# One decoder layer on eight cores: norm scale moved out of the transposed x, position bias product in rounded parts, W_v loaded with the second queries by keys

## What was changed

x is turned with its norm alone, and `mod[:, 1]` is multiplied in later, when `qw` is split and into the weights of the forget gates. The turns use four PSUM banks where two were used. The bias is made in float32r, with high and low parts of `rel_bias` stacked in 97 rows, after all turns and no longer between them; it is added to the scores as two float32r products. The last two of the eight first w_ada units are loaded after the first W_q. VectorE's ada tiles are spread anew, W_v goes to other places and loads after the second `queries_by_keys`, the first part of W_o right behind it. W_k comes in halves of its columns, and `queries_by_keys` goes by column block k.

```diff
@@ sync
-            sp.wait_ge(qw_mm, 2 * PAIRS)
+            sp.wait_ge(qw_mm, 2 * KD)
             sp.dma_start(wv_diff[:, :, :], w_v[0]).then_inc(wv_loaded[0], 16)
-            sp.wait_ge(q_rows_mm, 2)
             sp.dma_start(wv_fox[:, :, :], w_v[1]).then_inc(wv_loaded[1], 16)
-
+            load_o(0)
             sp.wait_ge(scores_mm, PASSES)
...
@@ scalar
-                act.wait_ge(xt_mm, k + 1)
-                act.activation(xt_hi[:, k, :], ps[:, 2 + k % 2, :], ACT.Copy, scale=mod[:, 1, k:k + 1]).then_inc(xt_hi_done, 1)
-
+            act.wait_ge(gain_ready, 1)
+            for k in range(4):
+                keys_high(2 * k)
+                keys_high(2 * k + 1)
+                first_mods(k)
+            for k in range(4, KD - 1):
+                first_mods(k)
...
+                for k in range(KD):
+                    act.wait_ge(qw_mm, KD * g + k + 1)
+                    act.activation(qw_hi[:, k, :, :].rearrange("p b c -> p (b c)"), ps[:, qw_bank(k), :], ACT.Copy,
+                                   scale=mod[:, 1, k:k + 1]).then_inc(qw_hi_done, 1)
...
@@ vector
             dve.wait_ge(silu_row_ready, 1)
-            ada_tiles(2)
-            dve.wait_ge(wfl_hi_done, 1)
-            V.tensor_tensor(wfl_lo[:, :, :], wfl_sb[:, :, :], wfl_hi[:, :, :].bitcast(F32), ALU.subtract).then_inc(wfl_lo_done, 1)
-            for k in range(1, KD):
+            for k in range(KD):
                 ada_tiles(2)
-                xt_low(k - 1)
-            xt_low(KD - 1)
+                if k < 4:
+                    xt_low(2 * k)
+                    xt_low(2 * k + 1)
...
+            dve.wait_ge(bias_hi_done, 1)
+            V.tensor_tensor(bias_lo[:, :], ps[:, 6, :], bias_hi[:, :].bitcast(F32), ALU.subtract).then_inc(bias_lo_done, 1)
+            dve.wait_ge(mod1_ready, 2 * KD)
+            steps.after(V.tensor_tensor(wfl_gained[:, :, :], wfl_sb[:, :, :], mod[:, 1, :].unsqueeze(2).to_broadcast([P, KD, FOX_HEADS]), ALU.mult))
...
-            qw_low(1)
+            for k in range(KD):
+                qw_low(1, k)
+                if k % 2 == 1:
+                    ada_tiles(1)
...
-            ada_tiles(6)
+            ada_tiles(9)
             mod_out(2)
+            mod_out(3)
+            mod_out(4)
             for n in range(TT, PASSES):
                 probs_low(n)
-            ada_tiles(8)
-            mod_out(3)
+            ada_tiles(3)
...
@@ tensor
             for k in range(KD):
                 keys_turned(k)
-                if k < KD - 1:
-                    for r in range(2 * k + 2, 2 * k + 4):
-                        bias_rows(r)
+            pe.wait_ge(table_ready, 1)
+            pe.wait_ge(relb_rows_ready, 2 * N_DIFF)
+            for r in range(BLK):
+                done = mm(ps[:, 6, :], relb_rows[:, r, :], table_r[:, CORES * r:CORES * r + T], start=(r == 0), stop=(r == BLK - 1))
+            done.then_inc(bias_mm, 1)
...
-                    mm(dst, ident[:, :], bias[:, T - width:], start=True, stop=False, skip_group_check=True)
+                    mm(dst, ident_r[:, :], bias_hi[:, T - width:], start=True, stop=False, skip_group_check=True)
+                    mm(dst, ident_r[:, :], bias_lo[:, T - width:], start=False, stop=False, skip_group_check=True)
```

More of the change, by code:

```diff
@@ L42 @@
 FL_LOW_ROW = 32
+BIAS_LOW_ROW = 64
+BIAS_ROWS = BIAS_LOW_ROW + 33
 A_SLOTS, UV_SLOTS = 3, 11
@@ L74, in bucket_table @@
 def bucket_table(core):
-    table = np.zeros((N_BUCKETS + 1, BIAS_LEN), np.float32)
+    table = np.zeros((BIAS_ROWS, BIAS_LEN), np.float32)
     exact = N_BUCKETS // 2
@@ L86, in bucket_table @@
             table[min(large, N_BUCKETS - 1), m] = 1.0
+    table[BIAS_LOW_ROW:BIAS_LOW_ROW + N_BUCKETS] = table[0:N_BUCKETS]
     return table
@@ L158, in build_layer @@
         xo = sb("xo", [P, HALF])
-        q_t, mask, cum_rows, cum_heads, spread, probs, product, diag, gate2, x1_rows = region(
+        q_t, mask, cum_rows, cum_heads, spread, probs, product, diag, gate2, x1_rows, keys_sb = region(
             "turn", 14 * KB,
@@ L225, in sem @@
             return ctx.enter_context(nc.semaphore(name))
-        vec_loaded, wfl_loaded, keys_loaded, xo_loaded, lam_loaded = (sem(n) for n in ("vec_loaded", "wfl_loaded", "keys_loaded", "xo_loaded", "lam_loaded"))
-        relb_loaded, table_loaded, forget_loaded, mask_loaded, places_loaded = (sem(n) for n in ("relb_loaded", "table_loaded", "forget_loaded", "mask_loaded", "places_loaded"))
+        vec_loaded, keys_loaded, xo_loaded, lam_loaded = (sem(n) for n in ("vec_loaded", "keys_loaded", "xo_loaded", "lam_loaded"))
+        bias_loaded, forget_loaded, places_loaded = (sem(n) for n in ("bias_loaded", "forget_loaded", "places_loaded"))
         x_loaded = [sem(f"x_loaded{i}") for i in range(TT)]
@@ L290, in _, with load_ada @@
                 sp.dma_start(xr[:, kb, :], x_in[:, kb, :]).then_inc(x_loaded[kb], 16)
-            for a in range(ADA1):
+            def load_ada(a):
                 if a >= A_SLOTS:
@@ L294, in _, with load_q, load_k, load_o @@
                 sp.dma_start(a_raw[:, a % A_SLOTS, :], w_ada[a]).then_inc(a_loaded[a % A_SLOTS], 16)
-            for g in range(2):
+            def load_q(g):
                 for i in range(2):
                     sp.dma_start(wq_of[g][:, 4 * i:4 * i + 4, :], w_q[g, :, 4 * i:4 * i + 4, :]).then_inc(wq_loaded[g][i], 16)
+            def load_k(g):
                 for i in range(2):
-                    sp.dma_start(wk_of[g][:, 2 * i:2 * i + 2, :], w_k[g, :, 2 * i:2 * i + 2, :]).then_inc(wk_loaded[g][i], 16)
-            sp.wait_ge(qw_mm, 2 * PAIRS)
+                    cols = slice(i * HALF, (i + 1) * HALF)
+                    sp.dma_start(wk_of[g][:, :, cols], w_k[g, :, :, cols]).then_inc(wk_loaded[g][i], 16)
+            for a in range(ADA1 - 2):
+                load_ada(a)
+            load_q(0)
+            for a in range(ADA1 - 2, ADA1):
+                load_ada(a)
+            load_k(0)
+            load_q(1)
+            load_k(1)
+            def load_o(i):
+                sp.dma_start(wo_sb[:, 2 * i:2 * i + 2, :], w_o[:, 2 * i:2 * i + 2, :]).then_inc(wo_loaded[i], 16)
+            sp.wait_ge(qw_mm, 2 * KD)
             sp.dma_start(wv_diff[:, :, :], w_v[0]).then_inc(wv_loaded[0], 16)
-            sp.wait_ge(q_rows_mm, 2)
             sp.dma_start(wv_fox[:, :, :], w_v[1]).then_inc(wv_loaded[1], 16)
+            load_o(0)
             sp.wait_ge(scores_mm, PASSES)
-            for i in range(1, 4):
-                sp.dma_start(wo_sb[:, 2 * i:2 * i + 2, :], w_o[:, 2 * i:2 * i + 2, :]).then_inc(wo_loaded[i], 16)
+            load_o(2)
+            load_o(3)
+            sp.dma_start(w_pq0[:, :, :, :], w_pq[0]).then_inc(pq_loaded[0], 16)
             sp.wait_ge(g_mm, KD // 2)
-            sp.dma_start(wo_sb[:, 0:2, :], w_o[:, 0:2, :]).then_inc(wo_loaded[0], 16)
-            sp.dma_start(w_pq0[:, :, :, :], w_pq[0]).then_inc(pq_loaded[0], 16)
+            load_o(1)
+            sp.wait_ge(turned, PASSES)
+            sp.dma_start(keys_sb[:, :, :], keys).then_inc(keys_loaded, 16)
             sp.wait_ge(g_mm, KD // 2 + KD)
@@ L325, in _ @@
             steps = Steps(pool, pool_steps)
-            steps.count(nc.gpsimd.memset(relb[:, :], 1.0))
+            steps.after(nc.gpsimd.memset(relb[:, :], 0.0))
+            steps.after(nc.gpsimd.memset(relb[N_BUCKETS:N_BUCKETS + 1, :], 1.0))
             steps.count(nc.gpsimd.memset(ident[:, :], 0.0))
@@ L341, in _ @@
                            allow_small_or_imprecise_dtypes=True).then_inc(consts_ready, 1)
-            steps.after(nc.gpsimd.memset(relb_rows[:, :, :], 0.0))
+            steps.after(nc.gpsimd.memset(relb_rows[:, :, :].bitcast(F32), 0.0))
             nc.gpsimd.memset(wfl_hi_lo[:, :, :].bitcast(F32), 0.0).then_inc(wfl_clear, 1)
-            pool.wait_ge(relb_loaded, 16)
+            pool.wait_ge(bias_loaded, 48)
+            steps.after(nc.gpsimd.tensor_copy(relb_hl[:, :], relb[:, :]))
+            low = slice(BIAS_LOW_ROW, BIAS_ROWS)
+            steps.after(nc.gpsimd.tensor_tensor(relb_hl[low, :], relb[low, :], relb_hl[low, :].bitcast(F32), ALU.subtract))
             for u in range(N_DIFF):
@@ L347, in _, with load_later_ada @@
                     rows = relb_rows[:, :, :].rearrange("b r q -> b (r q)")[:, (2 * u + m) * BLK::P + 1]
-                    nc.gpsimd.tensor_copy(rows, relb[:, u:u + 1].to_broadcast([N_BUCKETS + 1, BLK])).then_inc(relb_rows_ready, 1)
+                    nc.gpsimd.tensor_copy(rows, relb_hl[:, u:u + 1].bitcast(F32).to_broadcast([BIAS_ROWS, BLK])).then_inc(relb_rows_ready, 1)
+            nc.gpsimd.tensor_copy(table_r[:, :], table_sb[:, :]).then_inc(table_ready, 1)
+            nc.gpsimd.tensor_copy(ident_r[:, :], ident[:, :]).then_inc(table_ready, 1)
             nc.gpsimd.memset(q_t[:, :, :], 0.0).then_inc(consts_ready, 1)
             nc.gpsimd.memset(cum_rows[:, :], 1.0).then_inc(consts_ready, 1)
-            def load_ada(a):
+            def load_later_ada(a):
```

(111 more changed lines are left out.)

75 lines of the change are left out of this document (34 added, 41 removed).

## The program it belongs to

```python
mod = silu(c) @ w_ada + b_ada;  sh1, sc1, gt1, sh2, sc2, gt2 = split(mod, 6)
h = rmsnorm(x, g_pre_mix) * (1 + sc1) + sh1            # x: 512 x 1024
qd, kd, vd, qf, kf, vf, fl = split(h @ w_in)
cum = cumsum(log_sigmoid(fl + b_f))                    # forget gates, 8 heads
bias = rel_bias[t5_bucket(dist)]                       # 32 buckets x 4 heads
s_d = qd @ kd.T / 8 + bias                             # 4 heads, two maps each
o_d = rmsnorm((softmax(s_d[0]) - lam * softmax(s_d[1])) @ vd, g_subln) * (1 - lambda_init)
s_f = qf @ kf.T / 8 + cum_q - cum_k                    # 8 heads
o_f = softmax(s_f) @ vf
x = x + gt1 * rmsnorm(concat(o_d, o_f) @ w_o, g_post_mix)
h = rmsnorm(x, g_pre_ffn) * (1 + sc2) + sh2
q = h @ w_pq;  s = q @ sub_keys                        # 8 PEER heads, 2 halves of 128 keys
ids, g = top 16 of the sums of the two top 16
y = sum_k g_k * gelu(peer_u[ids_k] . h) * peer_v[ids_k]
return x + gt2 * rmsnorm(y, g_post_ffn)
```

## Baseline

| what | value |
|---|---|
| measured time, median of 3 | 433.69 us (428.5 to 434.26) |
| profiled execution | 437.45 us, span of its slowest core 435.7 us |
| spans of the eight cores | 411.4 to 435.7 us |
| busy: TensorE, VectorE, ScalarE, GpSimd | 313.1, 232.5, 93.1, 76.0 us |
| moved by DMA | 120.94 MB, mean 278 GB/s |

### Its profile

How to read it: one execution, slowest core, us unless ns; L and a number is a source line. 1 busy time by engine, 2 the same in 40 slices (tenths; PEclk the granted TensorE clock), 3 DMA queues, 4 the chain that set the end, 5 groups by cost and what they waited for, 6 DMA issues and landing times.

```text
span 435.7 us, 4135 instructions; the slowest of 8 cores (411.4 to 435.7 us)
## 1 busy us (share of the span) xinstructions
PE 313.1 (72%) x1536; PEld 193.5 (44%) x1536; DVE 232.5 (53%) x543; ACT 93.1 (21%) x199; POOL 76.0 (17%) x106
## 2 busy tenths in 40 slices
PE   0799999999999589999889568532545515345644
PEld 0365544869889589863669226100111101101111
DVE  2185522555786153765553478469533785343553
ACT  3532221723713301532240020011000110000002
POOL 4100001000000000100063303323333213333000
PEclk9999999999999955999975768878786678866756
DMA  6986999666026999689649999999999999999991
GB/s 142 321 287 226 284 324 347 226 200 220 2 68 232 286 335 340 211 291 323 244 153 290 322 339 338 337 345 338 338 323 302 335 330 343 330 338 335 338 365 53
DMA packets 17190, 120.94 MB, mean 278 GB/s; under 512 B 2388, under 2 KB 2772, under 8 KB 3602
## 3 DMA queue, kind: packets, MB, share of 16 engines
q0 software_dynamic: 11600, 83.98, 56.8%
q1 hardware_dynamic: 4832, 36.22, 26.2%
q10 hardware_dynamic: 738, 0.48, 0.6%
HBM read 120.41 MB, written 0.26 MB: 277 GB/s over the span
## 4 chain that ended last, share of the span: by engine, by line
PE 43%; DMA 40%; DVE 10%; issue 2%; ACT 2%; POOL 2%; SPq 1%; DVEq 0%; POOLq 0%
DMA uv_rows<-in_peer_uv,ids 34%; PE ps L953 6%; PE ps L1228 5%; PE ps L940 4%; PE ps L941 4%; PE ps L942 4%; PE ps L962 4%; PE ps L1006 3%; DMA xr<-in_x_in 3%; PE ps L1058 3%; DVE uv_rows L901 3%; DMA a_raw<-in_w_ada 3%; PE ps L985 2%; PE ps L1142 2%; PE ps L1081 2%
## 5 line engine op out<-in xcount | busy, mean ns | idle before, releaser
L1228 PE MATMUL ps<-uv_rows,diag 128*64 128x512 f32 x256 | 88.9, 857 | 91.9 <-DVE diag L913 91.9
L901 DVE CUSTOM_DVE_ANT_0 uv_rows<-uv_rows,ps 128x1024 f32<-128x1024 f32 x64 | 77.4, 1220 | 83.6 <-DMA uv_rows<-in_peer_uv,ids 83.5
L1228 PEld LDWEIGHTS ps<-uv_rows,diag 128*64 128x64 f32 x256 | 23.8, 197 | 154.8 <-DVE diag L913 107.6
L371 POOL DMA_INDIRECT uv_rows<-in_peer_uv,ids x64 | 60.4, 944 | 157.9 <-PE ps L1228 114.0
L632 DVE CUSTOM_DVE_ANT_0 a_raw<-a_raw,silu_row 128x1024 f32<-128x1024 f32 x48 | 56.5, 1219 | 24.0 <-DMA a_raw<-in_w_ada 24.0
L571 ACT ACTIVATE act_sb<-dots 128x4 f32<-128x4 f32 (+2 forms) x19 | 3.9, 205 | 170.9 <-DVE dots L901 170.9
L355 POOL DMA_DIRECT2D a_raw<-in_w_ada x16 | 8.5, 532 | 168.2 <-DVE mod_sum L632 113.2
L953 PE MATMUL ps<-table_sb,relb_rows 33*128 33x512 f32 x32 | 30.2, 1097 | 0.0
L1188 PEld LDWEIGHTS ps<-h,w_pq 128*128 128x128 f32 x192 | 28.2, 239 | 1.6 <-issue 1.6
L1188 PE MATMUL ps<-h,w_pq 128*128 128x64 f32 x192 | 28.4, 323 | 0.0
L940 PE MATMUL ps<-xt_hi,qw_hi 128*128 128x512 f32 (+3 forms) x64 | 21.4, 335 | 0.6 <-DVE qw_lo L700 0.6
(11 more groups left out here) (240 smaller groups left out, 446.5 us busy)
## 6 DMA issues: line engine op xcount, KB each, us to landing
a_raw<-in_w_ada POOLq DMA_DIRECT2D x16, 1024.0 KB, 8.8
a_raw<-in_w_ada SPq DMA_DIRECT2D x8, 1024.0 KB, 7.4
w_pq<-in_w_pq SPq DMA_DIRECT2D x4, 2048.0 KB, 17.7
wo_sb<-in_w_o SPq DMA_DIRECT2D x4, 1024.0 KB, 15.0
xr<-in_x_in SPq DMA_DIRECT2D x4, 512.0 KB, 12.8
wq_diff<-in_w_q SPq DMA_DIRECT2D x2, 1024.0 KB, 12.6
wk_diff<-in_w_k SPq DMA_DIRECT2D x2, 1024.0 KB, 18.2
wq_fox<-in_w_q SPq DMA_DIRECT2D x2, 1024.0 KB, 22.7
```

The source lines that it names most:

```text
L371: pool.indirect_dma_start(uv_rows[:, n % UV_SLOTS, :], None, peer_uv, bass.IndirectOffsetOnAxis(ap=ids[:, n:n + 1], axis=0)).then_inc(uv_l ...
L901: V.tensor_tensor_reduce(uv_rows[:, slot, 0:D], uv_rows[:, slot, 0:D], ps[:, 5:7, :].rearrange("p a n -> p (a n)"), 1.0, 0.0, ALU.mult, AL ...
L1228: done = mm(ps[half * OWN:(half + 1) * OWN, 0, :], diag[:, g % DIAGS, e, :], uv_rows[:, slot, D + half * HALF:D + (half + 1) * HALF], star ...
```

## On the chip

The edit cost 1.3% of the run time.

The changed kernel takes 439.89 us (median of four, 439.41 to 454.77), the kernel before 433.64 us on the same chip; the ratio is 1.0133, with a 95% interval from 1.0101 to 1.0165. 418 us had been forecast, 409 to 427. The profiled execution took 440.33 us, with a span of 438.5 us on core 2, its slowest; all rows of after are of that core. One of the four executions, at 454.77 us, had one die at a lower clock and is left out of the ratio. The profile of the kernel before took 437.45 us, 3.8 us over that kernel's median, so the two profiles lie only 2.9 us apart where the medians lie 6.2 us apart.

What follows compares the result with a forecast made beforehand. TensorE, held by float32 bias products, was taken to bound the stretch to 64.5 us, and VectorE after the change. The sum was 433.7 - 16 - 2 + 2 + 1 = 419; 418 us was predicted, 409 to 427 in eight of ten cases.

Steps and rivals of the forecast that it cites:

- the bias products: Between turns of x after 21 us: 26 us of float32 products go, 16 new ones take an estimated 4 to 6 us.
- the first stretch: From 21 us to the first query product: VectorE now ends last, queries begin near 49 instead of 64.5 us, 16 us gained.
- the middle: Scores and second low parts: smaller bias products and an earlier score start give 2 us, four ada tiles take about 2 back.
- the nine tiles were called even: Before the forgetting group's low parts: nine tiles cost VectorE 3.7 us more, W_v competes, earlier tiles help; even, 1 us lost.
- The rival's 441 us: W_v, W_o and nine ada tiles queue together, VectorE waits 22 us more for w_ada: 441 us; no separate chance given.

## Afterwards

### Why the prediction was wrong

**The main cause of the measured outcome.** Nine w_ada tiles stand ahead of the low parts of the forgetting group's probabilities, and the loads have three slots of two tiles. At this point of the order five tiles' data are at hand. The sixth tile's unit is asked for at 133.5 us, when the first of the nine has freed a slot, and lands at 147.4 us; the eighth's is asked for at 135.8 us and lands 18.64 us later. VectorE reaches the low parts at 157.5 us, TensorE sits idle for 15.0 us, and its next 64 products take 13.55 us at a granted clock of 0.50, where with all nine tiles behind the low parts they take 7.09 us at 1.00. With four of the nine tiles (and the two short sums that need them) put behind the low parts, and nothing else touched, the kernel took 416.8 us, with all nine behind 416.5 us; as changed it took 439.9 us. These times are of three series, in which the kernel before took 432.8, 428.8 and 433.6 us. In the series of the 416.5 us the changed kernel itself was not run; with only its W_v loads sent earlier it took 440.2 us there. Against the kernel before in the same series, the changed kernel is 1.3% slower and the one with all nine tiles behind 2.8% faster (ratio 0.9724, 0.9684 to 0.9764). The change without the place of those four tiles of 1.2 us is a gain; their place is what loses it.

**Right: the bias products.** It was said that 30.2 us of float32 products would turn into 4 to 6 us. They took 4.0 us, at 401 ns each. The turns of x, freed of them, ended before 30 us, where the kernel before ends them at 64.5 us.

**Mis-sized: the first stretch.** The queries were to begin near 49 us, with VectorE's 16 tiles and eight low parts ending last, 16 us gained. The sum counted VectorE's work, but it left out the transfers: VectorE stood 9.6 us in two waits for w_ada (up to 47.2 and up to 51.7 us), whose last two units of the eight are now loaded behind W_q, and ended its last tile at 54 us. The last query product came at 56.1 instead of 68.8 us: 12.7 us gained.

**Mis-sized: the middle.** The smaller bias products and the early start of the scores were to give 2 us and the four tiles between the second low parts to take 2. The 2 us gained are not seen: from the last query product to the first turn of the probabilities the changed kernel takes 44.5 us, the kernel before 44.0. From that turn to the last exponential the lead fell from 12.2 to 4.8 us. The four tiles cost 4.9 us of this and not 2: first turn to first product of the forgetting scores takes 9.1 us, against 4.2 in the kernel before and 4.2 with the four tiles moved behind the low parts. Behind that the first 12 products of the scores (110.0 to 115.1 us) take 0.43 us each, where the rest, and all in the kernel before, take 0.23: 2.4 us. The granted clock is 0.67 in 106 to 120 us, against 1.00 before. The kernel with the four tiles moved still took 441.4 us: VectorE met a wait for w_ada behind them (a unit asked for at 113.3 us landed 12.63 us later), and the last exponential came at 136.8 instead of 131.1 us.

**The step that failed: the nine tiles were called even.** The forecast said that nine tiles instead of six would cost 3.7 us more of VectorE "if the data are there", and that the other effects around them, the late W_v among them, were even, with 1 us lost. The data weren't there. From the last exponential to the low parts the kernel before took 17.0 us (135.9 to 152.9), the changed one 26.4 us (131.1 to 157.5): 9.4 us lost at this step alone, and the low parts turned from 4.8 us ahead to 4.6 us behind. Tiles were counted as VectorE's time, 1.22 us, where each pair beyond the slots costs a round of slot, request and landing. The half clock behind the wait is not part of this loss, since the 64 products take 13.55 us in the kernel before too; it is part of what moving the tiles gives back. The terms of the sum come to 418.7 us, and 418 was forecast.

**The rival's 441 us.** A way to the other side was told: W_v, W_o and w_ada queue together, VectorE waits 22 us more for w_ada, and the time is 441 us. That this is near the 439.9 us is luck in its size. VectorE's waits for w_ada in 62 to 220 us did not grow by 22 us but fell from 22.5 to 14.7 us, W_v had no part in them, and a share of W_o in them was not tested; what it had right is that VectorE waits for w_ada at this place.

**Why W_v is not the cause.** The change sends its 4 MB at 101 us, when the transfers are about to be full. With both W_v loads sent at 72 us the kernel took 440.2 us, and the low parts came at 158.0 us; with the tiles behind as well, 417.5 us. The transfer share fell to 0.20 in 106 to 120 us, and nothing could use that: all slots were held until VectorE freed one. A load that waits for a slot is not helped by free transfers before it is asked for.

**What the earlier tiles give.** Putting the tiles behind the low parts in the kernel before, with none of the change, gave 436.1 us against 432.8 us: its last w_ada tile still ended at 200 us and TensorE waited 14.0 us for it further on. In the changed kernel with nine tiles behind, the last tile starts at 170.9 us. That reads as two parts that pay only together, tiles taken early enough and not ahead of what TensorE waits for. No run took the earlier tiles alone out of the change, so that it is they, and not its other parts, that let the new order pay is not shown.

**What is open.** Why the forgetting scores start at half clock: with the four tiles moved, TensorE was busy for 21.52 of the 22 us from 84 to 106 us, at a granted clock of 1.00, and on that core too the first products of the scores start 0.43 us apart. Why the unit that VectorE waits for takes 18.64 us to land, against a median of 9.4 us. The 1.3% of the result rests on the kernel before being limited by cores at half clock, as told below.

### What to carry to other kernels

When filler work with streamed operands is put ahead of a critical step, count not its busy time but the pieces whose data are already at hand: here five tiles were free and the sixth cost a full round of freeing a slot, asking and landing, 14 to 19 us. A wait for a load is read together with the moment at which the load was asked for; if that is just before, transfers that were free earlier do not help; another order did here, and another slot might, which no run tried. And the idle stretch of TensorE was paid twice here: 15.0 us of waiting, and 6.5 us more for the 64 products behind it at half clock.

### What the runs showed of the hardware

**The kernel before has two kinds of cores.** The windows of 42 to 65 us on cores 1 and 3 of the kernel before, in this order:

```profile
42.00:65.00 23.00, 23.00 (x52) 11.39 (x52) 9.10 (x16) 5.82 (x14) 0.41 (x1) 0.50 1.00 322
```

```profile
42.00:65.00 23.00, 20.00 (x130) 14.36 (x128) 10.89 (x18) 8.24 (x17) 1.65 (x3) 0.93 1.00 332
```

and the bias products on cores 7 and 3 (shortest, median and longest in ns, first and last start):

```profile
L953 PE MATMUL ps<-table_sb,relb_rows x32: 1057/1057/1219, 14.1 to 61.5; 33*128 33x512 f32 x32
```

```profile
L953 PE MATMUL ps<-table_sb,relb_rows x32: 589/589/1216, 13.2 to 41.2; 33*128 33x512 f32 x32
```

On cores 1, 2, 6 and 7 TensorE is busy for 43.5 to 44.0 of the 44 us from 21 to 65 us and yet its products take 1057 ns, half clock, 1.2 GHz; on cores 0, 3, 4 and 5 the same products take 589 ns, and their last query product is at 48.4 to 53.5 us, before the 53.1 to 56.3 us of the changed kernel. These four cores end at 411.4 to 421.1 us, the others at 428.2 to 435.7. In the kernel before with its tiles behind the split came again, with cores 5 and 6 at 1057 ns as the slow ones. So the 12.7 us were gained against the half-clock cores alone, which set the time; against the others the changed kernel had nothing to gain in this stretch. Its own cores lie within 430.4 to 438.5 us. A core is not of one kind for good: in one execution of the kernel before, the long cores are 0, 2, 5 and 6 (423.5 to 427.0 us, the others 403.9 to 410.7), in another 0, 3, 4 and 7 (423.6 to 425.1 us, the others 405.7 to 407.5). What puts a busy core into one kind or the other no run here shows.

**The clock's record isn't to be trusted alone.** Core 7 of the kernel before has a granted clock of 1.00 recorded in 42 to 65 us, as have cores 2 and 6, with the same 1057 ns for its products as core 1, recorded at 0.50. The tenths of PEclk in the page before, which is of core 7, are too high there for the same reason. The Trainium skill, "TensorE: Matmul & The Clock Gate", section "Seeing it yourself", warns that the clock's events in a trace have been seen to be unreliable and that the gate has been seen stuck at a quarter of the clock for over 50 us. The trace agrees with the first, by the 1.00 of core 7 beside its 1057 ns; what stays low here is half clock, for some 45 us. Here the duration of one kind of product decides.

**Queues share the transfers.** W_o (two parts) and the first part of w_pq, 4 MB from the sync queue, go out at 131 to 133 us, beside the w_ada units of GpSimd's queue at 133.5 and 135.8 us. Those take 13.8 and 18.64 us to land, where the median of such a unit over the whole run is 9.4 us. The Trainium skill, "DMA: Bandwidth & Descriptors", section "Issuing engines are not separate DMA queues", says that transfers started by different engines run on the same 16 DMA engines and interleave; the trace agrees, since w_ada, asked for from GpSimd, lands later than its median while the sync queue has 4 MB under way. No run here took W_o and w_pq out of that stretch, so their share of the landing time stays argued.
